# Distance tables at the start, modulation blocks read by early attention, gate's projection ahead of the value projection

## The chip, the cores and the metric

The kernel runs on the 8 cores of one Trainium2 chip, two dies of four cores each. Each core computes 128 of the 1024 output rows, so the cores share no results, only the memory that holds the weights. The metric is the device time in microseconds (us) of the slowest core, the median of several executions.

A core has five engines with a queue of instructions each, in order within a queue, and joined by semaphores: TensorE (PE, matmul), VectorE (DVE), ScalarE (ACT), GpSimd (POOL) and SyncE (SP), which here only issues DMAs.

## What is computed

One decoder layer on x (1024 x 1024, float32) with a condition vector c. Shortened:

```python
mod = silu(c) @ w_mod + b_mod                     # six rows of 1024
sh_m, sc_m, ga_m, sh_f, sc_f, ga_f = split(mod, 6)
h = rmsnorm(x, g_pre_mix) * (1 + sc_m) + sh_m
u_conv, q, kv, gl = split(h @ w_in)
y_conv = rmsnorm(short_conv_mixer(u_conv, conv_w), g_conv_out)
k_cmp, v_cmp, k_sel, v_sel, k_win, v_win = split(kv, 6)
gates = sigmoid(gl)
y_attn = nsa_mixer(q, ..., gates)  # per head: softmax(q k * scale - slope * distance) v,
                                   # over compressed, selected and window keys, weighed by gates
y = concat(y_conv, rmsnorm(y_attn, g_attn_out)) @ w_out
x = x + ga_m * rmsnorm(y, g_post_mix)
h = rmsnorm(x, g_pre_ffn) * (1 + sc_f) + sh_f
f = (silu(h @ w_gate) * (h @ w_up)) @ w_down      # w_gate, w_up 1024 x 2816
x = x + ga_f * rmsnorm(f, g_post_ffn)
```

## The kernel before

Weights come in blocks of 1 MB (128 x 2048 float32), in the order of the list `STREAM`, through 12 places of SBUF. SP issues one block after another and ahead of each waits until its place is free (`RAW_BEFORE` says whose place it takes); a block that waits holds back all behind it. The kinds are:

- `m01`: modulation for the first norm; `a`: the weights of the first pass, loaded beside it.
- `kw` and `v`: projections of window keys (with the 24 gate columns) and of values. `wc1`: compression. `q`, `c`, `wo`: query, convolution, output.
- `m25`: sixteen blocks of the other four modulation rows. Each is read by two DVE steps of 1024 columns (`mod_later`). Blocks 0 to 7 give shift and scale of the second norm, 8 to 11 are summed into `macc_kv` (the gate row ga_m), 12 to 15 into `macc_own` (ga_f). `row_sums` then adds up the 128 partitions of such a tile by a matmul with ones.
- `gu`, `dn`: gate and up projection in 22 blocks, down projection in 12.

A matmul with float32 accuracy is three matmuls of rounded parts (`three`, L1238 to L1240): ACT rounds a block to its high part (`split_hi`, L677), DVE subtracts it for the low part (`split_lo`, L920), in three places for high parts.

The stages, in PE's order, with core 7's times:

1. **Start and first pass**, to 73.5 us. x is normed and transposed; for each of eight column tiles k, DVE forms the modulation (`mod_first`, L928), ACT scales and rounds h, DVE takes the low part (L980), and PE multiplies by `a`. POOL takes the roots, then makes three distance tables (`dist_win`, `dist_cmp`, `dist_sel`, from `iota`, `affine_select` and the padding masks `padm`, `padc`) between its copies of h (`hown`).
2. **Projections** `ITEMS`: two of window keys, eight of values, then gate, each into one of two PSUM banks in turn; a bank comes free when DVE has taken the low part of what stood in it (`it_free`). `MODS_BESIDE` says how many modulation steps DVE has done after each item.
3. **Compression** (L1336), then four query tiles (L1357).
4. **Attention**: `ORDER` is a list of slots, laid out by hand. S are score matmuls, R the DVE step that adds distances, K the twelve convolution tiles (L1357), T/H/L/V transposes, rounding and products with v, D modulation steps in the slots of `DSLOTS`, X/XL the splits of the first two `gu` blocks, Y the output projection.
5. **FFN**: second norm, transposes, with `WARM` extra matmuls while PE would stand; gate and up by five chunks of 512 and one of 256, transposes of the product (L1509); then down. In the down part DVE reads `m25` blocks 14 and 15 (L959) and PE takes the row sums of `macc_own` (L1347).

## Time and profile before

| | us |
|---|---|
| median of 3 runs | 338.68 (336.64 to 351.14) |
| profiled execution, its own time | 337.03 |
| its span on the slowest core (core 7) | 335.2 |
| spans of cores 0 to 7 | 328.7, 333.6, 334.2, 330.1, 333.1, 328.7, 334.5, 335.2 |
| PE busy on core 7 | 300.8 (90%) |
| DVE, ACT, POOL busy | 245.6, 183.0, 84.5 |
| DMA | 84.40 MB, mean 252 GB/s |

The span runs from the first to the last instruction of a core; the time has 1.8 us around it. A matmul's busy time is counted to its modelled end, so PE's 90% is not 90% of what it could do. All times below are of one profiled execution.

### The profile page before, as it was taken

To read this page: it belongs to the slowest core of one execution; us is meant where nothing else is said; L and a number is where in the kernel's file an instruction comes from. 1 tells how busy PE (TensorE), PEld (TensorE's weight loads), DVE (VectorE), ACT (ScalarE), POOL (GpSimd) and SP (SyncE) were. 2 spreads that over 40 slices of the span, in tenths; PEclk is the share of its full clock that TensorE was granted. 3 is DMA by queue.
4 is the path that set the end of the run, shared out by engine and by line. 5 is a ranking of instruction groups with operands and counts; after the bars stand their busy time and mean duration, and the time that the engine had idled before them with its cause. 6 is when DMAs were issued, how large, how long until landed. Compare 5 with 4: busy or idle time off the path is not lost.

```text
span 335.2 us, 4498 instructions; the slowest of 8 cores (328.7 to 335.2 us)
## 1 busy us (share of the span) xinstructions
PE 300.8 (90%) x1646; PEld 246.3 (73%) x1646; DVE 245.6 (73%) x400; ACT 183.0 (55%) x285; POOL 84.5 (25%) x132
## 2 busy tenths in 40 slices
PE   4676997999999969989999899869999999799993
PEld 1234876889999959889889665338788888678782
DVE  0569999529888134778889979563898998789942
ACT  3576553547641532444558673366787777565530
POOL 1569764020001000896664320310000000000001
PEclk9996997999998989999999999979999999988886
DMA  6899999730993099999993015298999999999601
GB/s 170 304 345 328 338 323 335 264 127 0 299 309 147 13 299 358 344 340 339 347 342 130 3 53 197 74 307 270 354 335 354 346 341 357 339 317 349 208 0 63
DMA packets 14056, 84.40 MB, mean 252 GB/s; under 512 B 1745, under 2 KB 2897, under 8 KB 4946
## 3 DMA queue, kind: packets, MB, share of 16 engines
q1 hardware_dynamic: 13970, 84.11, 74.4%
q8 instruction: 13, 0.21, 0.2%
q14 instruction: 9, 0.07, 0.1%
q0 software_dynamic: 64, 0.01, 0.0%
HBM read 83.59 MB, written 0.52 MB: 251 GB/s over the span
## 4 chain that ended last, share of the span: by engine, by line
PE 61%; DVE 14%; DMA 10%; issue 4%; ACT 4%; POOL 2%; SPq 2%; DVEq 0%; POOLq 0%; ACTq 0%
PE ps L1238 14%; PE ps L1239 14%; PE ps L1240 14%; DMA raw<-in_c 7%; PE ps L1357 3%; DVE raw L928 3%; DMA xin<-in_x_ctx 3%; PE ps L1336 3%; PE ps L1421 3%; DVE hlo L980 2%; PE ps L1384 2%; DVE macc_own L959 2%; PE ps L1463 1%; PE ps L1347 1%; PE ps L1464 1%
## 5 line engine op out<-in xcount | busy, mean ns | idle before, releaser
L920 DVE TENSOR_TENSOR low<-raw,whi 128x2048 fp32r<-128x2048 f32 (+2 forms) x15 | 32.4, 2160 | 8.6 <-ACT whi L677 8.4
L1357 PE MATMUL ps<-hown,raw 128*128 128x130 f32 (+1 forms) x224 | 29.0, 286 | 3.8 <-DMA raw<-in_q 3.2
L677 ACT ACTIVATE whi<-raw 128x2048 fp32r<-128x2048 f32 (+2 forms) x15 | 27.2, 1810 | 9.3 <-PE ps L1240 9.3
L1357 PEld LDWEIGHTS ps<-hown,raw 128*128 128x128 f32 x224 | 27.9, 201 | 4.4 <-issue 4.0
L653 POOL TENSOR_SCALAR ms_own<-ms_half 128x1 f32<-128x1 f32 x2 | 0.6, 301 | 112.7 <-ACT osum L850 112.7
L823 ACT ACTIVATE pth<-ps 128x512 fp32r<-128x512 f32 (+2 forms) x32 | 17.2, 539 | 18.3 <-PE ps L1421 18.2
L1238 PE MATMUL ps<-whi,h2hi 128*128 128x512 f32 (+1 forms) x64 | 25.0, 391 | 0.0
L1238 PE MATMUL ps<-hhi,ahi 128*128 128x512 f32 x48 | 20.9, 435 | 4.3 <-DVE hlo L980 4.3
L1240 PE MATMUL ps<-whi,h2lo 128*128 128x512 f32 (+1 forms) x64 | 24.1, 377 | 0.0
L815 ACT ACTIVATE prob<-prob,smin 128x64 f32<-128x64 f32 (+2 forms) x24 | 18.4, 767 | 7.1 <-DVE smin L1103 7.1
L702 ACT ACTIVATE hn<-ps,sh,a 128x512 f32<-128x512 f32 x16 | 12.3, 772 | 17.9 <-issue 14.4
L1123 DVE TENSOR_TENSOR ptl<-ps,pth 128x512 fp32r<-128x512 f32 (+2 forms) x32 | 19.7, 618 | 2.3 <-ACT pth L823 2.0
L920 DVE TENSOR_TENSOR low<-raw,whi_kv 128x2048 fp32r<-128x2048 f32 x8 | 18.3, 2288 | 4.0 <-ACT whi_kv L677 4.0
L622 POOL TENSOR_SCALAR prob<-prob,wgt 128x64 f32<-128x64 f32 (+2 forms) x24 | 18.5, 786 | 9.7 <-DVE wgt L1117 9.7
L928 DVE CUSTOM_DVE_ANT_0 raw<-raw,cbs,vec 128x1024 f32<-128x1024 f32 x16 | 20.3, 1280 | 0.1
L928 DVE CUSTOM_DVE_ANT_0 raw<-raw,cbs,b 128x1024 f32<-128x1024 f32 x16 | 20.2, 1279 | 0.0
L1239 PE MATMUL ps<-hlo,ahi 128*128 128x512 f32 x48 | 20.1, 419 | 0.0
L1239 PE MATMUL ps<-low,h2hi 128*128 128x512 f32 (+1 forms) x56 | 20.1, 359 | 0.0
L1239 PE MATMUL ps<-low,hhi 128*128 128x256 f32 (+2 forms) x72 | 20.0, 278 | 0.0
L1240 PE MATMUL ps<-whi,hlo 128*128 128x256 f32 (+2 forms) x72 | 20.0, 278 | 0.0
L1240 PE MATMUL ps<-hhi,alow 128*128 128x512 f32 x48 | 19.9, 416 | 0.0
L1238 PE MATMUL ps<-whi,hhi 128*128 128x256 f32 (+2 forms) x72 | 19.9, 277 | 0.0
(243 smaller groups left out, 858.1 us busy)
## 6 DMA issues: line engine op xcount, KB each, us to landing
raw<-in_m SPq DMA_DIRECT2D x21, 1024.0 KB, 16.2
raw<-in_gu SPq DMA_DIRECT2D x12, 1024.0 KB, 16.1
raw<-in_dn SPq DMA_DIRECT2D x8, 1024.0 KB, 19.5
raw_kv<-in_gu SPq DMA_DIRECT2D x6, 1024.0 KB, 18.1
raw<-in_c SPq DMA_DIRECT2D x5, 1024.0 KB, 19.0
xin<-in_x_ctx SPq DMA_DIRECT2D x8, 512.0 KB, 10.9
raw_cmp<-in_gu SPq DMA_DIRECT2D x4, 1024.0 KB, 11.4
raw<-in_q SPq DMA_DIRECT2D x2, 1024.0 KB, 6.7
```

The lines of the kernel that those rows point to most:

```text
L622: r = nc.gpsimd.tensor_scalar(v, v, wgt[:, u % 2, s:s + 1], 1.0, ALU.mult, ALU.mult)
L677: nc.scalar.activation(hi_block(n), raw_block(n), ACT.Copy).then_inc(w_hi, 1)
L702: nc.scalar.activation(hn[:, p % 4, :], ps[:, B_T[p % 2], :], ACT.Identity, scale=a1[:, k:k + 1], bias=sh1[:, k:k + 1]).then_inc(hn_done, 1)
L815: nc.scalar.activation(v, v, ACT.Exp, bias=smin[:, u % 2, s:s + 1], scale=-1.0, accum_out=ssumexp[:, u % 2, s:s + 1]).then_inc(e_done, 1)
L823: nc.scalar.activation(pth[0:n_, m % NPB, 0:w], ps[0:n_, B_PT + m % NPT, 0:w], ACT.Copy).then_inc(pt_hi, 1)
L920: nc.vector.tensor_tensor(lo_block(n), raw_block(n), hi_block(n).bitcast(F32), ALU.subtract).then_inc(w_lo, 1)
L928: nc.vector.tensor_tensor_reduce(w, w, cbs[:], 1.0, init, ALU.mult, ALU.add, dst).then_inc(mod_acc, 1)
L1123: nc.vector.tensor_tensor(ptl[0:n_, m % NPB, 0:w], ps[0:n_, B_PT + m % NPT, 0:w], pth[0:n_, m % NPB, 0:w].bitcast(F32), ALU.subtract).then ...
L1238: nc.tensor.matmul(dst, shi, mhi, start=start, stop=False)
L1239: nc.tensor.matmul(dst, shi, mlo, start=False, stop=False)
L1240: return nc.tensor.matmul(dst, slo, mhi, start=False, stop=stop)
L1357: r = nc.tensor.matmul(dst, w[:, j % 2, k, :], hown[:, k, NCV - width:NCV], start=(k == 0), stop=(k == DT - 1))
```

## The change

- **Tables.** POOL makes the three tables first thing, while x is loaded, with its roots between; DVE forms the masks and adds them (`dist_ok`, `pad_ok`, `pad_in`). The first tile of x is now loaded ahead of `vec`.
- **Modulation.** `m25` 0 to 11 come ahead of the query blocks, 12 to 15 between the convolution blocks. DVE reads 24 of the 32 steps by the end of the value projection, two in the query stage, six in attention. None is left after. Row sums of `macc_own` are made while PE stands ahead of the FFN, in the place of two of the five extra matmuls.
- **Gate.** Its projection, and the ACT and DVE work on it, comes third, ahead of the eight value items; `kw`'s place is freed after the first value matmuls, and takes `m25` 8.

```diff
-STREAM += [("m25", _i, BLK, "mod") for _i in range(4)] + [("wc1", 0, BLK, "pe")]
-STREAM += [("m25", _i, BLK, "mod") for _i in range(4, 6)] + [("wc1", 1, BLK, "pe")]
-STREAM += [("m25", _i, BLK, "mod") for _i in range(6, 8)] + [("q", 0, BLK, "pe"), ("q", 1, BLK, "pe"),
-           ("c", 0, BLK, "pe")]
+STREAM += [("m25", _i, BLK, "mod") for _i in range(6)] + [("wc1", 0, BLK, "pe")]
+STREAM += [("m25", _i, BLK, "mod") for _i in range(6, 11)] + [("wc1", 1, BLK, "pe"), ("m25", 11, BLK, "mod")]
+STREAM += [("q", 0, BLK, "pe"), ("q", 1, BLK, "pe"), ("c", 0, BLK, "pe"), ("m25", 12, BLK, "mod")]
 for _i in range(1, 6):
     STREAM.append(("c", _i, BLK, "pe"))
-    if _i < 5:
-        STREAM.append(("m25", 7 + _i, BLK, "mod"))
+    if _i < 4:
+        STREAM.append(("m25", 12 + _i, BLK, "mod"))
...
-    if _i == 1:
-        STREAM += [("m25", 12, BLK, "mod"), ("m25", 13, BLK, "mod")]
...
-    if _i in GATE_AFTER:
-        STREAM.append(("m25", 14 + GATE_AFTER.index(_i), BLK, "mod"))
...
-ITEMS = [("kw", 0), ("kw", 1)] + [("v", t) for t in range(TT)] + [("gate", 0)] + [("q", j) for j in range(CT)]
+ITEMS = [("kw", 0), ("kw", 1), ("gate", 0)] + [("v", t) for t in range(TT)] + [("q", j) for j in range(CT)]
...
-DSLOTS = (-4, -3, -1, 0, 2, 3, 5, 6, 30, 32, 34, 36)
+MODS_GATE, LATE = 24, 26
+DSLOTS = (-4, -2, 0, 2, 4, 6)
...
-MODS_BESIDE = (2, 4, 5, 7, 8, 10, 11, 13, 14, 16)
+MODS_BESIDE = (10, 12, 12, 13, 14, 16, 17, 18, 20, 21, 22)
...
-        B_WARM, WARM, WARM_H2 = 7, 5, 2
-        B_MR = 2
+        B_WARM, WARM, B_WARM_H2, WARM_H2 = 2, 3, 0, 2
+        B_MR = 6
...
+            dve.wait_ge(pad_ok, 2)
+            nc.vector.tensor_scalar(padm[:], padm[:], vcol("tok0"), 0.0, ALU.add, ALU.is_lt).then_inc(pad_in, 1)
...
+            def table(dist, pad, nth):
+
+                dve.wait_ge(dist_ok, nth)
+                nc.vector.scalar_tensor_tensor(dist[:], pad, BIG, dist[:], ALU.mult, ALU.add).then_inc(tables, 1)
...
                 h_lo_chunk(k, 1)
+                if k >= DT - 2:
+                    mods_to(2 * (k - DT + 3))
             split_lo(AT["kw", 0])
+            mods_to(6)
             split_lo(AT["v", 0])
+            mods_to(8)
...
             for j in range(CT):
                 item_lo(("q", j))
+                if j in (1, 2):
+                    mods_to(MODS_GATE + j)
                 if j == 1:
                     dve.wait_ge(kc_hi, 1)
```

Three places show what the code's new order does to the queues. The first is POOL's queue. Before, at the start, the last roots of the first four tiles and then the first halves of the tables:

```order
L547 TENSOR_SCALAR ss<-ss 128x1 [waits x_sq]
L549 TENSOR_TENSOR rstd<-ss,half_neg 128x1 [waits x_ms]
L555 IOTA dist_sel 128x1024
L557 IOTA dist_win 128x640
L559 IOTA dist_cmp 128x64
L561 IOTA padm 128x1024
L563 IOTA padc 128x64
L565 IOTA nz 128x1
```

None of these six waits for anything, so they run when the roots are done. Later, in the first pass, the rest of them stands between the copies of h:

```order
L584 COPY hown<-hn 128x130 [waits hn_done] x3
L533 AFFINE_SELECT dist_win<-dist_win 128x640 [waits pchain]
L537 AFFINE_SELECT dist_win<-dist_win 128x640 [waits pchain]
L541 TENSOR_TENSOR dist_win<-dist_win,padm 128x640 [waits pchain]
L584 COPY hown<-hn 128x130 [waits hn_done]
L533 AFFINE_SELECT dist_cmp<-dist_cmp 128x64 [waits pchain]
L541 TENSOR_TENSOR dist_cmp<-dist_cmp,padc 128x64 [waits pchain]
L584 COPY hown<-hn 128x130 [waits hn_done]
L533 AFFINE_SELECT dist_sel<-dist_sel 128x1024 [waits pchain]
L541 TENSOR_TENSOR dist_sel<-dist_sel,padm 128x1024 [waits pchain]
L584 COPY hown<-hn 128x130 [waits hn_done] x3
```

Here POOL works on 640 or 1024 columns while DVE works on the low parts of h. POOL now, from its first instructions on:

```order
L524 MEMSET ones 128x128
L527 IOTA padm 128x1024
L527 IOTA padc 128x64
L527 IOTA dist_sel 128x1024
L531 AFFINE_SELECT dist_sel<-dist_sel 128x1024 [waits pchain]
L527 IOTA dist_win 128x640
L531 AFFINE_SELECT dist_win<-dist_win 128x640 [waits pchain]
L537 TENSOR_SCALAR ss<-ss 128x1 [waits x_sq]
L539 TENSOR_TENSOR rstd<-ss,half_neg 128x1 [waits x_ms]
L527 IOTA dist_cmp 128x64
L527 IOTA nz 128x1
```

The work on the tables has moved ahead of the first root and in between the roots; the additions and products with `padm` are gone from this queue, and eight copies of h stand there alone.

The second is SP's queue around the query blocks, before:

```order
L497 DMA raw<-in_m25 128x2048 [waits mod_acc] x2
L497 DMA raw<-in_q 128x2048 [waits mod_acc]
L497 DMA raw<-in_q 128x2048 [waits cmp_ps]
L497 DMA raw<-in_c 128x2048 [waits mod_acc]
L507 DMA cm<-in_gains 128x1024 [waits it_ps]
L508 DMA x1<-in_x_ctx 128x1024
L497 DMA raw<-in_c 128x2048 [waits w_done]
L497 DMA raw<-in_m25 128x2048 [waits w_done]
L497 DMA raw_cmp<-in_c 128x2048 [waits cmp_ps]
L497 DMA raw_cmp<-in_m25 128x2048 [waits cmp_ps]
L497 DMA raw<-in_c 128x2048 [waits mod_acc]
```

There the first query block waits for a modulation step, and the second for the end of the compression. SP now:

```order
L494 DMA raw<-in_wc1 128x2048 [waits mod_acc]
L494 DMA raw<-in_m25 128x2048 [waits mod_acc]
L494 DMA raw<-in_q 128x2048 [waits w_done]
L494 DMA raw<-in_q 128x2048 [waits mod_acc]
L494 DMA raw<-in_c 128x2048 [waits mod_acc]
L504 DMA cm<-in_gains 128x1024 [waits it_ps]
L505 DMA x1<-in_x_ctx 128x1024
L494 DMA raw<-in_m25 128x2048 [waits mod_acc]
L494 DMA raw<-in_c 128x2048 [waits cmp_ps]
L494 DMA raw<-in_m25 128x2048 [waits mod_acc]
L494 DMA raw_cmp<-in_c 128x2048 [waits cmp_ps]
L494 DMA raw_cmp<-in_m25 128x2048 [waits cmp_ps]
```

The first query block takes the value block's place (`w_done`), free when the compression begins, and the second stands right behind. The row after `cm` and `x1` is `m25` 12; with it 5 MB are issued from the first query block on.

The third is DVE in the query stage: low parts of q, and between them those of the compressed keys and values (KS and VC, by `kc_ok`, which PE's first score matmul waits for). Before, from the second query tile on:

```order
L1044 SCALAR_TENSOR_TENSOR qlo<-ps,qhi 64x128 x3
L1067 TENSOR_TENSOR KS<-ps,KS 64x2x64 [waits kc_hi]
L1070 TENSOR_TENSOR VC<-ps,VC 64x2x64
L1044 SCALAR_TENSOR_TENSOR qlo<-ps,qhi 64x128 [waits it_hi]
L1044 SCALAR_TENSOR_TENSOR qlo<-ps,qhi 64x128 x3
L1044 SCALAR_TENSOR_TENSOR qlo<-ps,qhi 64x128 [waits it_hi]
L1044 SCALAR_TENSOR_TENSOR qlo<-ps,qhi 64x128 x3
L1103 ISA prob,smin<-ps,dist_cmp 128x64 [waits s_ps,gate_ok]
```

Nothing here waits for a block of weights. DVE now, from the same place:

```order
L1053 SCALAR_TENSOR_TENSOR qlo<-ps,qhi 64x128 x3
L940 SCALAR_TENSOR_TENSOR macc_own<-raw,siluc,macc_own 128x1024 [waits mod_acc,raw_in5,brow_in1]
L1075 TENSOR_TENSOR KS<-ps,KS 64x2x64 [waits kc_hi]
L1078 TENSOR_TENSOR VC<-ps,VC 64x2x64
L1053 SCALAR_TENSOR_TENSOR qlo<-ps,qhi 64x128 [waits it_hi]
L1053 SCALAR_TENSOR_TENSOR qlo<-ps,qhi 64x128 x3
L940 SCALAR_TENSOR_TENSOR macc_own<-raw,siluc,macc_own 128x1024 [waits mod_acc]
L1053 SCALAR_TENSOR_TENSOR qlo<-ps,qhi 64x128 [waits it_hi]
L1053 SCALAR_TENSOR_TENSOR qlo<-ps,qhi 64x128 x3
L1111 ISA prob,smin<-ps,dist_cmp 128x64 [waits s_ps,gate_ok]
```

A modulation step that waits for `m25` 12 (`raw_in5`) stands ahead of KS and VC, and a second one ahead of the last low parts.

## Rows read from the trace of the kernel before

**Rows 1.** Slowest core: span and mean granted TensorE clock
```profile
core 7: 335.2 us, clock 0.944
```

**Rows 2.** Timeline of VectorE, core 7: start us, us, line, operation, count
```profile
50.66 3.44 DVE L980 TENSOR_TENSOR hlo<-hn,hhi 128x512 fp32r<-128x512 f32 x2
```

**Rows 3.** Timeline of GpSimd, core 7, same stretch
```profile
50.34 2.61 POOL L541 TENSOR_TENSOR dist_sel<-dist_sel,padm 128x1024 f32<-128x1024 f32 x1
```

**Rows 4.** Timeline of TensorE, core 7; in brackets idle before it and releaser
```profile
46.47 0.47 PE L1238 MATMUL ps<-hhi,ahi 128*128 128x512 f32 x1 [0.57 <-DVE hlo L980]
...
53.64 0.47 PE L1238 MATMUL ps<-hhi,ahi 128*128 128x512 f32 x1 [1.97 <-DVE hlo L980]
...
73.48 0.30 PE L1238 MATMUL ps<-hhi,whi 128*128 128x320 f32 x1
```

**Rows 5.** Stretches of core 7: busy us; then granted clock, DMA, GB/s
```profile
54.00:58.00 4.00, 4.00 (x13) 3.20 (x12) 3.97 (x9) 0.51 (x2) 0.25 (x1) 0.63 0.97 336
104.00:110.00 6.00, 6.00 (x40) 6.00 (x41) 5.42 (x10) 0.19 (x1) 1.44 (x2) 0.72 0.14 55
298.00:310.00 12.00, 11.70 (x45) 9.16 (x44) 11.70 (x8) 6.43 (x4) 0.00 (x0) 0.81 1.00 346
```

**Rows 6.** Timeline of VectorE, core 7, start of the projections
```profile
78.16 0.99 DVE L1017 TENSOR_TENSOR KS<-ps,KS 64x320 fp32r<-64x320 f32 x2 [0.23 <-ACT KS L756]
79.18 1.28 DVE L928 CUSTOM_DVE_ANT_0 raw<-raw,cbs,vec 128x1024 f32<-128x1024 f32 x1
```

**Rows 7.** Timeline of TensorE, core 7: values, gate, compression, first matmul of each
```profile
80.50 0.22 PE L1238 MATMUL ps<-whi,hhi 128*128 128x128 f32 x1
...
102.92 0.18 PE L1238 MATMUL ps<-whi,hhi 128*128 128x24 f32 x1
...
105.52 0.69 PE L1336 MATMUL ps<-cin,raw_hn 128*128 128x129 f32 x4
```

**Rows 8.** Weight loads issued at 114.6 and 118.3 us: time to landing
```profile
DMA to landing us min/median/max: 7.2/7.2/7.2
...
L497 SPq DMA_DIRECT2D raw<-in_m x1: 596/596/596, 118.3 to 118.3; - x1
DMA to landing us min/median/max: 16.2/16.2/16.2
```

**Rows 9.** Timeline of TensorE, core 7: first score, convolution tiles 7 and 12
```profile
127.06 0.28 PE L1402 MATMUL ps<-KS,qhi 128*128 128x64 f32 x1
...
144.25 0.46 PE L1357 MATMUL ps<-hown,raw 128*128 128x130 f32 x2 [0.62 <-DMA raw<-in_c]
...
160.70 1.95 PE L1357 MATMUL ps<-hown,raw 128*128 128x130 f32 x16
```

**Rows 10.** Timeline of TensorE, core 2: conv tile 12
```profile
162.51 1.95 PE L1357 MATMUL ps<-hown,raw 128*128 128x130 f32 x16
```

**Rows 11.** Timeline of VectorE, core 7, end of attention
```profile
207.06 2.67 DVE L959 SCALAR_TENSOR_TENSOR macc_own<-raw,siluc,macc_own 128x1024 f32<-128x1024 f32 x2
```

**Rows 12.** Timeline of TensorE, core 7, end of attention
```profile
212.89 0.33 PE L1483 MATMUL ps<-ident,ob 128*128 128x128 f32 x1 [0.77 <-DVE ob L1158]
```

**Rows 13.** Timeline of TensorE, core 7: down part, row sums, last matmul
```profile
292.01 0.44 PE L1509 MATMUL ps<-ident,aa 128*128 128x128 f32 x2 [2.28 <-DVE aa L1211]
...
313.09 2.27 PE L1347 MATMUL ps<-macc_own,ones 128*128 128x512 f32 x4
...
329.11 0.43 PE L1240 MATMUL ps<-whi,alo 128*128 128x512 f32 x1
```

**Rows 14.** Timeline of ScalarE, core 7: splits that wait for TensorE
```profile
249.52 1.92 ACT L677 ACTIVATE whi<-raw 128x2048 fp32r<-128x2048 f32 x1 [0.80 <-PE ps L1240]
252.24 1.92 ACT L677 ACTIVATE whi_kv<-raw 128x2048 fp32r<-128x2048 f32 x1 [0.80 <-PE ps L1240]
...
318.61 1.92 ACT L677 ACTIVATE whi_kv<-raw 128x2048 fp32r<-128x2048 f32 x1 [3.34 <-PE ps L1240]
321.76 1.06 ACT L677 ACTIVATE whi<-raw 128x1024 fp32r<-128x1024 f32 x1 [1.23 <-PE ps L1240]
```

More of the change, by code:

```diff
@@ L209, in attention_order @@
         put(MR0 + 2 * hf + 1, "MV", 2, hf)
-    for i in range(16, 28):
-        put(DSLOTS[i - 16], "D", i // 2, i % 2)
+    for i in range(LATE, 2 * 16):
+        put(DSLOTS[i - LATE], "D", i // 2, i % 2)
     for i in range(2):
@@ L467, in _ @@
         def _(sp):
+            sp.dma_start(xin[:, 0, :], dram["x_ctx"][0]).then_inc(x_in[0], 16)
             sp.dma_start(vec[:], dram["vec"]).then_inc(vec_in, 16)
             sp.dma_start(raw_hn[0:1, 0:D], dram["crow"]).then_inc(crow_in, 16)
-            for t in range(4):
+            for t in range(1, 4):
                 sp.dma_start(xin[:, t, :], dram["x_ctx"][t]).then_inc(x_in[t], 16)
@@ L780, in _ @@
                        for hf in range(2) for g in range(N_KV)])
-            for n, it in enumerate(ITEMS[:2 + TT]):
+            for n, it in enumerate(ITEMS[:3 + TT]):
                 item_hi(it)
-                more.pop(0)()
+                if it[0] != "gate":
+                    more.pop(0)()
                 if n < 2:
@@ L795, in _ @@
                                      bias=pb[:, kv:kv + 1]).then_inc(gelu_ok, 1)
-            item_hi(("gate", 0))
             for j in range(CT):
@@ L985, in _ @@
             nc.vector.tensor_scalar(b2[:], vcol("b_sc2"), 1.0, None, ALU.add).then_inc(b1_ok, 1)
-            for t in range(4):
-                x_scale(t)
+            dve.wait_ge(pad_ok, 2)
+            nc.vector.tensor_scalar(padm[:], padm[:], vcol("tok0"), 0.0, ALU.add, ALU.is_lt).then_inc(pad_in, 1)
+            nc.vector.tensor_scalar(padc[:], padc[:], vcol("tok0"), 0.0, ALU.add, ALU.is_lt).then_inc(pad_in, 1)
+            def table(dist, pad, nth):
+                dve.wait_ge(dist_ok, nth)
+                nc.vector.scalar_tensor_tensor(dist[:], pad, BIG, dist[:], ALU.mult, ALU.add).then_inc(tables, 1)
+            dve.wait_ge(pad_in, 2)
+            table(dist_sel, padm[:], 1)
+            x_scale(0)
+            x_scale(1)
+            table(dist_win, padm[:, WIN0:], 2)
+            table(dist_cmp, padc[:], 3)
+            x_scale(2)
+            x_scale(3)
             dve.wait_ge(b1_ok, 2)
@@ L1184, in _ @@
                                         ).then_inc(h2_lo, 1)
+            for hf in range(2):
+                row_sums(1, hf, B_MR + hf, 3 + hf)
             def a_lo_part(c):
@@ L1311, in _ @@
                 r.then_inc(it_ps, 1)
+            bank = item_start(("gate", 0))
+            toks = slice(OWN0, SEQ)
+            for k in range(DT):
+                r = three(bank[:, 0:NG], hhi[:, k, toks], hlo[:, k, toks], khi[:, k, P:], klo[:, k, P:], k == 0,
+                          k == DT - 1)
+            r.then_inc(it_ps, 1)
             pe.wait_ge(w_lo, NTH[nv] + 1)
@@ L1320, in _ @@
                               k == 0, k == DT - 1)
+                    if (t, k) == (0, 0):
+                        r.then_inc(w_done, 1)
                 r.then_inc(it_ps, 1)
-            bank = item_start(("gate", 0))
-            toks = slice(OWN0, SEQ)
-            for k in range(DT):
-                r = three(bank[:, 0:NG], hhi[:, k, toks], hlo[:, k, toks], khi[:, k, P:], klo[:, k, P:], k == 0,
-                          k == DT - 1)
-            r.then_inc(it_ps, 1)
             pe.wait_ge(cin_ok, 8)
@@ L1489, in _ @@
                 out_block(i, (CT - 1,))
+            for hf in range(2):
+                row_sums(3, hf, B_MR + hf)
             for _i in range(WARM):
@@ L1500, in _ @@
             for _i in range(WARM_H2):
-                nc.tensor.matmul(ps[:, B_WARM, :], ident[:], hown[:, 0:HALF // P, 0:P], start=True, stop=True)
+                nc.tensor.matmul(ps[:, B_WARM_H2, :], ident[:], hown[:, 0:HALF // P, 0:P], start=True, stop=True)
             def a_transpose(c):
@@ L1530, in _ @@
             for i, (s, k0, nk) in enumerate(DN):
-                if i == GATE_SUM:
-                    pe.wait_ge(silu_ok, len(CHUNKS))
-                    pe.wait_ge(a_ok, len(CHUNKS))
-                    for hf in range(2):
-                        row_sums(3, hf, B_MR + hf)
                 n = AT["dn", i]
```

109 lines of the change are left out of this document (45 added, 64 removed).

## The prediction

> **What bounds the kernel now.** I read the spans of the cores first, then the timelines of PE and of the engines it waits for, stage by stage, on core 7, which sets the end with 335.2 us [rows 1]. The profiled execution took 337.03 us, 1.65 less than the median of 338.68; I make the sum against 337.03. PE is the bound nearly everywhere, so what counts is where PE waits or runs slowly.
>
> In the first pass PE waits for the low part of h, 0.57 us at 46.5 and 1.97 us at 53.6 [rows 4]. The pair of subtractions that it waits for took 3.44 us [rows 2]. That is 1024 columns, for which DVE needs 1.2 us elsewhere (a modulation step of 1024 columns took 1.28, overlap included [rows 6]). Over just this time POOL ran its 2.61 us addition of the mask [rows 3]. After the wait the granted clock was 0.63 over 4 us, a mix of 2.4 and 1.2 GHz [rows 5]. In the projections PE runs from 80.5 through gate (102.92) to the compression (105.52) without a wait [rows 7], but after gate's 24-column matmuls the granted clock was 0.72 over 6 us [rows 5]. Attention begins at 127.06; of its twelve convolution tiles the seventh waited 0.62 us for its weights, and the twelfth started at 160.70 [rows 9], on core 2 at 162.51 [rows 10]. At the end of attention DVE is on the path with two modulation steps of 2.67 us [rows 11], though PE waits only 0.77 us, since it has output matmuls of its own to do [rows 12]. In the gate and up projections splits come every 2.72 us and wait for PE [rows 14]: PE sets the pace, not the DMA. In the down part the pace is 3.15 us, at a granted clock of 0.81 [rows 14, 5].
>
> **First pass: -4.6 us.** Removed from POOL: two mask products, three additions, four selections. The two waits go (2.54 us). With the second goes the slow clock behind it, 4 us x 0.37 = 1.5. That is 4.0; I add 0.6, an estimate from the same slowing, for DVE operations ahead of this stretch that shared their time with POOL's table work. Bounds: 0, if the low parts are late for another reason, and -5.5. What comes to DVE (two mask operations and three additions, together about 2800 columns, at 1.2 us per 1024 some 3.3 us) lies where DVE waits for x to arrive and for its roots; without that cover it would cost up to 3.3. POOL's work lies under the same loads. What is late next is PE itself: its queue of a pass has then no gap. The projections start at 73.5 - 4.6 = 68.9.
>
> **Modulation steps ahead of the key items, and the banks: +1.6 us.** DVE now does two more steps (2.4 us) between the low part of the value weights and that of the first key item, and two more before the second. Counted from the first key matmul (73.48 [rows 4]): the low part of the first item ended at 5.7 (78.16 + 0.99 [rows 6]), now at some 7.8, with 0.3 of waiting gone. PE finishes both key items at 7.0 (80.50 - 73.48 [rows 7]), and gate needs the first bank: PE waits 0.8. Gate takes 2.6 (105.52 - 102.92 [rows 7]), to 10.4. The first value item needs the second bank, which DVE frees at 7.8 + 2.4 + 1.0 = 11.2: 0.8 again. Then eight value items, 22.4 (102.92 - 80.50 [rows 7]): the compression starts at 33.6, before at 32.0 (105.52 - 73.48). From below this can be 0, if DVE gets ahead; from above 3.
>
> **Clock after gate: +1.6 us.** On core 7 the slow clock after gate's narrow matmuls cost 6 us x 0.28 = 1.7 [rows 5], all in the compression. Now it falls on the value items and makes the compression later, and what the compression gains is not got back, because attention no longer starts by it (next). Bounds 0 and 2.
>
> **Start of attention: +0.3 us.** The new wait is DVE's, for `m25` 12 in the query stage. Behind it on DVE stand KS and VC, and PE's first score matmul waits for them. `m25` 12 completes the 5 MB issued when the compression starts. Before, `m25` 8 stood just so, behind 4 MB from the second query block on: issued at 118.35, landed 16.2 us later at 134.5, that is 19.9 us after the query block's issue at 114.63 [rows 8]. So it lands 19.9 us after the compression starts; a step of 1.28 and the two small subtractions of 0.3 each follow, and the first score matmul comes at 21.8. Before it came at 127.06 - 105.52 = 21.5, held there by the late second query block. The wait for that block goes, and this one takes its place: PE is through with the compression and the queries some 5 us earlier and stands. Bounds: -3 if DMAs from an idle queue land sooner, +3 if the slow clock after such a stand reaches the first tiles.
>
> **Convolution tiles: -1.1 us.** The weights of the seventh tile are the tenth MB in the new queue, five behind `m25` 12. A MB takes 3.2 us between landings (19.9 less the first 7.2, over 4 MB), so they land 19.9 + 5 x 3.2 = 35.9 us after the compression's start. PE wants them at 21.8 + 144.25 - 127.06 - 1.1 = 37.9. They are there, by 2 us. The wait of 0.62 and a like one of 0.48 ahead of it go. Six modulation steps stand beside these tiles where eight did; DVE had gaps there, so nothing. The twelfth tile then starts at 160.7 - 4.6 + 1.6 + 1.6 + 0.3 - 1.1 = 158.5.
>
> **End of attention: -0.8 us.** Four steps of about 1.25 us leave DVE, but PE waited 0.77 us [rows 12]; behind that its own output matmuls end the time. The extra matmuls ahead of the FFN are replaced by row sums of nearly the same length: 0. Earlier loads of `gu` and the 4 MB fewer in the FFN: 0, since PE sets that pace.
>
> **Down part: -2.6 us.** From 292.01 to 329.11 [rows 13], eleven blocks' worth in 37.1 us. At 3.15 us a block it is 34.7. The rest is the row sums, 2.27 [rows 13], and what DVE's four steps delay. Both go; a remainder of 0.2 for the first transposes stays.
>
> **Sum.** -4.6 + 1.6 + 1.6 + 0.3 - 1.1 - 0.8 - 2.6 = -5.6: 337.03 - 5.6 = 331.4 us.
>
> **Rivals.**
>
> *The slow clock of the down part comes earlier (slower than before).* Core 7 ran at 0.81 from about 295 to the end [rows 5]. If it begins with the FFN, at some 221 us of the new kernel, 65 us that I count at the pace of 2.72 go at 3.15 [rows 14], 0.158 more for each: +10, 341.5 us. Against 338.68 it decides when the slow clock holds 46 us more (7.3 / 0.158) than I count, so from about 240 on. For it: the cores come closer together, and the matmuls of the FFN closer too. Against it: on core 7 the same dense stretch from 228 to 290 ran at full clock. The Trainium skill (TensorE: Matmul & The Clock Gate, on the peak-current limiter) says that a die goes to 13/16 of the clock once three of its cores run dense matmuls; 13/16 is 0.8125, so the trace agrees with the size, and by that rule alone this rival would be the forecast. Chance 0.12.
>
> *No core has the slow clock at the end.* Then core 7's down part takes 11 x 2.72 = 29.9 and not 34.7, and its time falls to 326.6. Core 2, with 334.2, is next; it starts its twelfth tile 1.8 us later than core 7 [rows 10], and with the like gains (2.2 there, 0.8, and 4.3 in the down part at full clock) it ends the kernel at 334.2 - 7.3 + 1.8 = 328.7. Chance 0.18.
>
> *The wait for `m25` 12 eats the start.* Where DMA is slower, as core 2's late tile suggests, and the clock stays low after the stand, both upper ends hold (+3 and some): 331.4 + 3.5 = 335. Chance 0.16.
>
> *The tables were not what held the low parts.* ACT or the loads hold them too, and of the 4.6 nothing comes: 336.0. For it: DVE must also wait for ACT's rounding of `a`. Against: the 3.44 us is the operation itself, not a wait ahead of it. Chance 0.08.
>
> **How the numbers follow.** The forecast has 0.42, the rest (0.04) is what I have not thought of. The forecast with its bounds is 329.5 to 333.5. A range of 327.5 to 337 takes in all but the earlier slow clock. Two per cent, about what a measurement of this kernel can tell from no change, is 6.8 us: faster means below 331.9. More than half of the forecast's case lies there, and the second rival: 0.45. Slower by 2% is above 345.4, only the far end of the first rival and surprises: 0.06. Within 2%: 0.49.
>
> **What would show it.** The pair of subtractions before a pass takes 1.3 us, PE has no wait of over 0.3 us from the second tile on, and the key items start near 69. PE waits 0.8 us at gate and at the first value item. DVE stands for `raw<-in_m` between the second and third query tile, and PE stands about 5 us ahead of the first score matmul. The twelfth tile starts at 157 to 160 on all cores. The down part takes 35 us at 0.81 or 30.2 at full clock, with no idle of DVE's making. The sum would be wrong by a clock that differs in these stretches, or by a load that lands late behind SP's new waits.

## The result, and the profile after

The changed kernel is slower: 344.68 us median of 4 executions (340.33 to 345.03), the kernel before 337.66 (336.16 to 351.14). The ratio is 1.018, 95% interval 1.011 to 1.025. The forecast was 331.4, with a range of 327.5 to 337.0. On the chips used, many executions had one or more pairs of cores at a clock of 0.81 for much of attention and the FFN, which made them 10 us and more longer; the ratios leave these out where a kernel had enough others, and elsewhere I compare cores whose profile shows no such stretch.

The profiled execution took 340.33 us, 3.3 more than the profiled one of before, with no core below 333.9. The stages below are those of this execution. The other three executions took 344.5 to 345.03, their slowest cores at a mean clock of 0.912 to 0.929 where every core of the profiled one has 0.934 or more, so a part of the 1.8% may be that clock; how large a part is not shown. Two cores of the spans by core (which answer to [rows 1]):

```profile
core 1: 338.5 us, clock 0.939
core 7: 336.1 us, clock 0.944
```

Core 7 is 0.9 us longer than before, core 1, which was at full clock at the end in both profiles, 4.9. I took the start of each stage from the TensorE timelines of both kernels. In us, as change of each stage's length (the last column is the mean of all eight cores):

| stage | forecast | core 7 | core 1 | mean |
|---|---|---|---|---|
| to the first key matmul | -4.6 | -6.5 | -4.1 | -5.0 |
| key items, gate, values, to the compression | +3.2 | +10.8 | +11.4 | +11.0 |
| compression to the first score matmul | +0.3 | +1.3 | +4.8 | +4.2 |
| first score to the twelfth convolution tile | -1.1 | +1.9 | -2.7 | -1.1 |
| from there to the gate and up projections | -0.8 | -1.1 | -0.9 | -0.7 |
| gate and up | 0 | +0.7 | +0.1 | +0.5 |
| down part to the last matmul | -2.6 | -6.5 | -3.8 | -4.5 |
| sum | -5.6 | +0.6 | +4.9 | +4.4 |

The second line is the greater loss, and in the mean of the cores the third is one too, which core 7 hardly shows. The forecast was made for core 7 alone: the sum runs from +0.6 there to +8.4 on core 5, and the slowest core is now another.

**First pass.** VectorE's timeline of core 7 (start us, us, line, operation, count) has the pair of subtractions that took 3.44 us [rows 2] at 1.28:

```profile
52.40 1.28 DVE L961 TENSOR_TENSOR hlo<-hn,hhi 128x512 fp32r<-128x512 f32 x2
```

The kernel before had a second slow pair, at 39.32. Both slow pairs run beside a long addition of POOL's (this one beside 640 columns, the other beside 1024 [rows 3]), while the pair between them, beside POOL's work on 64 columns, took 1.41:

```profile
39.32 3.18 DVE L980 TENSOR_TENSOR hlo<-hn,hhi 128x512 fp32r<-128x512 f32 x2
45.52 1.41 DVE L980 TENSOR_TENSOR hlo<-hn,hhi 128x512 fp32r<-128x512 f32 x2
...
40.06 1.89 POOL L541 TENSOR_TENSOR dist_win<-dist_win,padm 128x640 f32<-128x640 f32 x1
```

In the changed kernel PE has no wait between 33.9 us and gate on this core, where it stood 0.57 and 1.97 us [rows 4]. The tables now lie before the first tiles; the addition of the longest one takes DVE 1.22 us, under the loads of x:

```profile
6.71 1.22 DVE L974 SCALAR_TENSOR_TENSOR dist_sel<-padm,dist_sel 128x1024 f32<-128x1024 f32 x1
```

**Projections.** TensorE's timeline of core 7: the first key matmul, the first of gate (24 columns), of the first value item (128 columns), of the fourth (256 columns), and of the compression. They answer to [rows 7] and the last row of [rows 4]:

```profile
67.01 0.30 PE L1241 MATMUL ps<-hhi,whi 128*128 128x320 f32 x1
...
74.95 0.28 PE L1241 MATMUL ps<-whi,hhi 128*128 128x24 f32 x1 [0.75 <-DVE KS L1026]
...
78.61 0.45 PE L1241 MATMUL ps<-whi,hhi 128*128 128x128 f32 x1
...
94.01 0.52 PE L1241 MATMUL ps<-whi,hhi 128*128 128x256 f32 x1
...
109.81 0.39 PE L1342 MATMUL ps<-cin,raw_hn 128*128 128x129 f32 x2
```

The wait of 0.75 us for the bank is the 0.8 of the forecast. But gate takes 3.7 us, not 2.6, and the eight value items 31.2 us (78.6 to 109.8) where they took 22.4 [rows 7]. The stretches of core 7 say why (busy us of PE, PEld, DVE, ACT and POOL with their counts, then the granted clock, DMA share, GB/s; before in [rows 5]):

```profile
54.00:58.00 4.00, 4.00 (x20) 3.23 (x19) 3.36 (x8) 2.80 (x5) 0.40 (x1) 1.00 1.01 330
74.00:80.00 6.00, 5.25 (x33) 5.06 (x31) 5.88 (x11) 4.86 (x9) 0.00 (x0) 0.72 1.00 345
80.00:86.00 6.00, 6.00 (x30) 6.00 (x29) 3.10 (x8) 1.48 (x3) 0.00 (x0) 0.50 0.89 288
86.00:92.00 6.00, 6.00 (x30) 6.00 (x30) 1.49 (x3) 1.48 (x3) 0.00 (x0) 0.50 0.93 302
92.00:98.00 6.00, 6.00 (x33) 6.00 (x33) 2.70 (x5) 1.46 (x3) 0.68 (x1) 0.58 0.51 182
98.00:104.00 6.00, 6.00 (x52) 6.00 (x52) 3.36 (x6) 2.55 (x7) 0.77 (x2) 1.00 0.53 178
```

The first stretch, 0.63 before, is at 1.00: the slow clock at this place of the first pass is gone. From 76.6 us, within gate, the clock is 0.50, that is 1.2 GHz, through all three items of 128 columns, though PE is busy 6.00 of 6.00 us there. It comes back at 97.1, 3.1 us after the first 256-column matmul. PE issues 30 matmuls in 6 us at half clock, and 52 at full clock. All eight cores show the same, with the clock back 3.1 to 4.5 us after the first 256-column matmul.

**Start of attention.** DVE stands 6.89 us (labelled issue; it waits for `m25` 12, whose load lands at 130.7, 20.9 us after the compression's start) between the second query tile and VC:

```profile
130.69 1.28 DVE L940 SCALAR_TENSOR_TENSOR macc_own<-raw,siluc,macc_own 128x1024 f32<-128x1024 f32 x1 [6.89 <-issue]
...
132.32 0.28 DVE L1078 TENSOR_TENSOR VC<-ps,VC 64x128 fp32r<-64x128 f32 x1
```

and PE for it:

```profile
132.66 0.42 PE L1408 MATMUL ps<-KS,qhi 128*128 128x64 f32 x1 [6.88 <-DVE VC L1078]
```

The first score matmul comes 22.9 us after the compression's start, forecast 21.8. On the other cores it is 21.2 to 24.6. What I had put down only as a bound came too: on core 7 the clock was 0.50 from 128 to 138 us, through the first tiles.

**Down part.** The first transposes and the last matmul of core 7, answering to [rows 13]:

```profile
299.13 0.44 PE L1516 MATMUL ps<-ident,aa 128*128 128x128 f32 x2 [2.28 <-DVE aa L1221]
...
329.74 0.39 PE L1243 MATMUL ps<-whi,alo 128*128 128x512 f32 x1
```

and two of ACT's splits, 2.72 us apart, where they were 3.15 apart [rows 14]:

```profile
320.70 1.92 ACT L658 ACTIVATE whi_kv<-raw_cmp 128x2048 fp32r<-128x2048 f32 x1 [0.80 <-PE ps L1243]
...
323.42 1.06 ACT L658 ACTIVATE whi<-raw 128x1024 fp32r<-128x1024 f32 x1 [0.80 <-PE ps L1243]
```

In this profile no core has the 0.81 clock, so the down part takes 30.6 us on core 7. Core 1, at 2.4 GHz in both, went from 34.4 to 30.6.

### The profile page after: what moved, and what is told of

Read it like the earlier page. It is cut to its first block, busy times and chain, and to the rows that moved or that the text cites. A ratio compares the mean times of both kernels' runs of the same rounds, so it can differ in the third digit from the quotient of the medians.

```text
span 338.5 us, 4488 instructions; the slowest of 8 cores (333.9 to 338.5 us)
## 1 busy us (share of the span) xinstructions
PE 300.4 (89%) x1642; PEld 248.9 (74%) x1642; DVE 241.7 (71%) x405; ACT 184.0 (54%) x286; POOL 67.0 (20%) x125
## 4 chain that ended last, share of the span: by engine, by line
PE 65%; DVE 10%; DMA 7%; ACT 6%; issue 6%; POOL 4%; SPq 2%; DVEq 0%; POOLq 0%; ACTq 0%
PE ps L1241 14%; PE ps L1243 14%; PE ps L1242 14%; PE ps L1363 5%; PE ps L1390 4%; DMA xin<-in_x_ctx 4%; DMA raw<-in_m 3%; PE ps L1427 3%; ACT whi L658 2%; DVE raw L909 2%; PE ps L1469 2%; PE ps L1254 2%; PE ps L1470 2%; DVE low L901 1%; PE ps L1408 1%
## 5 line engine op out<-in xcount | busy, mean ns | idle before, releaser
L901 DVE TENSOR_TENSOR low<-raw,whi 128x2048 fp32r<-128x2048 f32 (+2 forms) x15 | 31.3, 2088 | 9.9 <-ACT whi L658 9.9
L658 ACT ACTIVATE whi<-raw 128x2048 fp32r<-128x2048 f32 (+2 forms) x15 | 26.3, 1754 | 13.2 <-PE ps L1243 13.2
L1241 PE MATMUL ps<-whi,hhi 128*128 128x256 f32 (+2 forms) x72 | 24.4, 339 | 1.5 <-DVE KS L1026 1.5
L1408 PE MATMUL ps<-KS,qhi 128*128 128x512 f32 (+2 forms) x40 | 16.2, 415 | 9.5 <-DVE VC L1078 8.8
L1242 PE MATMUL ps<-low,hhi 128*128 128x256 f32 (+2 forms) x72 | 24.2, 336 | 0.0
L1243 PE MATMUL ps<-whi,hlo 128*128 128x256 f32 (+2 forms) x72 | 24.1, 335 | 0.0
L1241 PE MATMUL ps<-hhi,ahi 128*128 128x512 f32 x48 | 20.1, 420 | 2.5 <-DVE hlo L961 2.5
L1241 PEld LDWEIGHTS ps<-whi,hhi 128*128 128x128 f32 x72 | 18.1, 252 | 1.9 <-DVE KS L1026 1.0
L1242 PE MATMUL ps<-hlo,ahi 128*128 128x512 f32 x48 | 19.4, 405 | 0.0
## 6 DMA issues: line engine op xcount, KB each, us to landing
raw<-in_c SPq DMA_DIRECT2D x5, 1024.0 KB, 15.2
```

The source lines that it names most:

```text
L658: nc.scalar.activation(hi_block(n), raw_block(n), ACT.Copy).then_inc(w_hi, 1)
L901: nc.vector.tensor_tensor(lo_block(n), raw_block(n), hi_block(n).bitcast(F32), ALU.subtract).then_inc(w_lo, 1)
L1241: nc.tensor.matmul(dst, shi, mhi, start=start, stop=False)
L1242: nc.tensor.matmul(dst, shi, mlo, start=False, stop=False)
L1243: return nc.tensor.matmul(dst, slo, mhi, start=False, stop=stop)
L1408: nc.tensor.matmul(dst, qhi[:, HPU * u + h, :], KS[:, g, o:o + n_], start=True, stop=False)
```

## The experiments

G below is the theory that gate's narrow matmuls take the clock down and the 128-column ones behind them don't bring it back. All kernels start from the changed one unless said otherwise. The median that stands with a run covers all its executions. The other theories and the rivals (D, W, W2, M, Q) are named in the expectations.

**wide3.** The first three value items at 256 columns:

```diff
-                w = 2 * P if t >= TT - WIN_T else P
+                w = 2 * P if t >= TT - WIN_T or t < 3 else P
```

> The changed kernel, with the first three value items computed 256 columns wide as the other five are (the further 128 columns are left unread). Measured in the changed kernel, core 7: the granted clock falls to 0.50 during gate's 24-column matmuls, stays there through all three 128-column value items, and is back 3.1 us after the 256-column ones begin; the eight items take 31.2 us where the kernel before took 22.4. Theory G (gate's narrow matmuls take the clock down, and the 128-column matmuls behind them don't get it back): the clock is back some 3 us into the first value item, the eight items take 24.4 us (3.1 + 177 matmuls at 0.12), the compression starts 6.8 us earlier, at about 103, and the kernel takes 6 to 7 us less, about the time of the kernel before or 1% less. Rival D (the loads that now run beside these items keep the clock down; the DMA share is 0.9 there and was 0 to 0.5): the clock stays at 0.50 to about 97 and nothing is gained. Rival W (the stands of 0.7 and 0.4 us ahead of gate and of the first value item take it down): can't be told from G here.

Measured: ratio to before 0.997 (0.994 to 1.000), median 349.57. The compression starts at 103.5 to 105.2 us on the eight cores, expected 103, and at 108.8 to 111.7 in the changed kernel. Stretches of core 0, in the columns of above:

```profile
core 0 of [0, 1, 2, 3, 4, 5, 6, 7], span 346.8 us
86.00:92.00 6.00, 6.00 (x52) 6.00 (x52) 3.23 (x9) 2.96 (x6) 0.00 (x0) 1.00 0.97 273
150.00:170.00 20.00, 20.00 (x136) 18.86 (x134) 12.53 (x32) 7.66 (x19) 9.80 (x19) 0.81 0.78 249
250.00:270.00 20.00, 20.00 (x81) 16.71 (x81) 16.22 (x10) 13.04 (x10) 0.00 (x0) 0.81 0.99 326
```

The clock is back at 1.00 before 86 us. With the same loads beside the items, rival D falls. The second and third row belong to another matter: cores 0, 1, 6 and 7 went to 0.81 in attention and stayed there until 296 to 298.

**wide1.** Only the first item is wide (`or t < 1`).

> The changed kernel, with only the first value item 256 columns wide; the second and third stay at 128. Theory G with its second half (128 columns don't get the clock back, but don't lose it either, as in the kernel before, where they ran at full clock behind the key items): the clock is back some 3 us into the first item and stays, the eight items take 24.0 us. Rival (128-column matmuls lower the clock by themselves when loads run beside them): it falls again during the second or third item, and the eight items take 27 to 30 us.

Measured: ratio 0.997 (0.993 to 1.001), median 345.34. The compression starts at 102.3 to 105.3. Core 0:

```profile
core 0 of [0, 1, 2, 3, 4, 5, 6, 7], span 331.3 us
80.00:86.00 6.00, 6.00 (x34) 6.00 (x33) 3.20 (x9) 1.04 (x3) 0.00 (x0) 0.57 0.81 302
86.00:92.00 6.00, 6.00 (x55) 6.00 (x54) 3.50 (x7) 3.38 (x7) 0.00 (x0) 1.00 1.05 258
```

The mean of 0.57 is half clock and then full. The clock is back at 82.1 to 85.7 us, late in the wide item or within 0.4 us behind it, and stays full through the rest of the second and third item, at 128 columns, on all eight cores. So here 24 wide matmuls brought the clock back, and 128-column ones held it.

**gate152.** Gate's matmuls take the whole key block as moving operand:

```diff
-  r = three(bank[:, 0:NG], ..., khi[:, k, P:], klo[:, k, P:], ...
+  r = three(bank[:, 0:P + NG], ..., khi[:, k, :], klo[:, k, :], ...
```

> The changed kernel, with gate's matmuls 152 columns wide (the key block's 128 further columns are computed again and left unread) instead of 24. The two stands of PE ahead of gate (0.7 us) and of the first value item stay. Theory G: the clock stays at 1.00 through gate and all value items, which take 22.4 to 22.8 us, and the compression starts 8.5 us earlier, at about 101.5; the kernel takes about 8 us less. Rival W (the stands take the clock down): it falls to 0.50 as before this edit, and the value items take 31.2. Rival D (the loads beside the value items): the same 31.2.

Measured: median 353.53 of 4, no ratio; profiled 339.16. Theory G had eight cores keep the clock; four did. No core fell during gate. Four cores (0, 2, 4, 7) kept 2.4 GHz, started the compression at 101.2 to 102.8 and did their last matmul at 316.6 to 320.0. The other four fell to 0.50 at 80.5 to 81.9, inside the 128-column items, started it at 107.6 to 109.0 and ended at 327.6 to 331.3. Core 0, then core 1:

```profile
core 0 of [0, 1, 2, 3, 4, 5, 6, 7], span 322.7 us
80.00:86.00 6.00, 6.00 (x57) 6.00 (x55) 4.61 (x10) 2.96 (x6) 0.00 (x0) 1.00 1.01 304
86.00:92.00 6.00, 6.00 (x53) 6.00 (x53) 4.41 (x10) 3.10 (x7) 1.45 (x2) 1.00 1.01 298
...
core 1 of [0, 1, 2, 3, 4, 5, 6, 7], span 337.4 us
80.00:86.00 6.00, 6.00 (x33) 6.00 (x32) 3.09 (x8) 1.48 (x3) 0.00 (x0) 0.54 1.00 288
86.00:92.00 6.00, 6.00 (x30) 6.00 (x30) 1.49 (x3) 1.48 (x3) 0.00 (x0) 0.50 0.98 281
```

This is the price within one execution, on one program: in the mean of four cores against four, 6.3 us at the compression and 10.1 at the end. It also shows that G is too simple: the clock can be lost in the 128-column matmuls without narrow ones ahead of them. PE stood 0.74 to 0.75 us ahead of gate and again ahead of the first value item on all eight cores, so the stands alone don't tell the four from the others.

**nostand24 and nostand.** Is it the stands of PE ahead of gate and the first value item? Four modulation steps move behind the low parts of the key items, with gate at 24 and at 152 columns:

```diff
             split_lo(AT["kw", 0])
-            mods_to(6)
             split_lo(AT["v", 0])
-            mods_to(8)
...
-MODS_BESIDE = (10, 12, 12, 13, 14, 16, 17, 18, 20, 21, 22)
+MODS_BESIDE = (4, 7, 9, 11, 13, 15, 17, 19, 20, 21, 22)
```

> The changed kernel with its 24-column gate, and the four modulation steps ahead of the key items' low parts moved behind them, one or two per item, so that PE doesn't stand ahead of gate (0.75 us) nor ahead of the first value item (0.4 us). Nothing is left out. Theory G (the narrow matmuls are enough): the clock still falls to 0.50 during gate or just behind it on all cores and stays there through the 128-column value items. Rival W (the stands are needed): it stays at 1.00 on some or all cores.

> The kernel with the 152-column gate and the same move of modulation steps. With the 152-column gate alone, four cores kept the full clock through the value items (compression at 101.2 to 102.8) and four lost it 1.7 to 3 us into them (107.6 to 109.0). Theory W2 (128-column matmuls hold the clock only where no stand is beside them, as in the kernel before, where all eight cores kept it): all eight cores keep the full clock, and the compression starts at 100.5 to 102 on each. Rival L (128-column matmuls lose it now and then by themselves in this place, stand or not): some cores lose it again.

Measured: medians 349.87 and 349.78 of three each, no ratio; what counts is the one profile of each. With 24 columns all eight cores fall although PE stands nowhere ahead of the items (on core 0 it is busy 6.00 of 6.00 us in 74 to 80); the compression starts at 106.2 to 109.5. Core 0:

```profile
core 0 of [0, 1, 2, 3, 4, 5, 6, 7], span 331.8 us
80.00:86.00 6.00, 6.00 (x30) 6.00 (x30) 5.90 (x13) 1.82 (x5) 0.00 (x0) 0.50 0.63 201
86.00:92.00 6.00, 6.00 (x30) 6.00 (x30) 3.70 (x7) 1.48 (x3) 0.00 (x0) 0.50 1.04 321
```

With 152 columns all eight keep 1.00, and the compression starts at 100.2 to 102.8. Core 0:

```profile
core 0 of [0, 1, 2, 3, 4, 5, 6, 7], span 329.1 us
80.00:86.00 6.00, 5.05 (x44) 4.77 (x44) 5.90 (x13) 3.53 (x8) 0.00 (x0) 1.00 0.66 212
86.00:92.00 6.00, 6.00 (x53) 6.00 (x53) 6.00 (x13) 2.72 (x7) 0.00 (x0) 1.00 1.01 336
```

So in this place the narrow gate takes the clock down without the stands, and rival W is out as the cause. Over all kernels here with a 24-column gate between the key and value items (the changed one twice, wide3, wide1, late, nostand24) it did so on 48 cores of 48. Behind the 256-column items, where before and the tables kernels below have it, the same 24 matmuls took the clock down on six cores of eight in before and on none, three and two of eight in the tables kernels: narrow matmuls alone don't decide it. W2 gains by two later runs: with the 152-column gate and 128-column items, the clock stayed on 24 cores of 24 where the stands ahead were moved away (nostand, final, final_c), against four of eight in gate152. It is not proven: in nostand PE stood 0.52 and 0.43 us within the 128-column items (5.05 us busy of 6.00) and the clock stayed.

**late.** Block 12's steps go beside the convolution tiles:

```diff
-MODS_GATE, LATE = 24, 26
-DSLOTS = (-4, -2, 0, 2, 4, 6)
+MODS_GATE, LATE = 24, 24
+DSLOTS = (-4, -3, -1, 0, 2, 3, 5, 6)
...
-                if j in (1, 2):
-                    mods_to(MODS_GATE + j)
```

> The changed kernel, with the two modulation steps of block 12 moved from between the query items to beside the convolution tiles (eight steps there, as in the kernel before). Nothing is left out. Theory M (DVE's wait for block 12 holds the first score matmul for most of the 6.9 us that PE stands, and the stand lowers the clock of the first tiles): attention starts 5 to 6 us earlier counted from the compression's start (22.9 us on core 7, to about 17), the 4 to 10 us at half clock behind it shrink, the twelfth tile starts 6 to 8 us earlier, and the kernel takes that much less, unless a load takes over. Rival Q (the queue of loads holds the convolution tiles anyway): by 3.2 us a MB the eleventh tile's weights land 45.5 us after the compression's start, at about 155, so it would bind only if the tiles came over 10 us earlier; if it binds, PE waits for the tiles' weights and the gain is under 2 us. The low clock at gate is untouched.

Measured: median 354.96. The ratio that was formed, 1.056 (1.050 to 1.062), sets executions with two pairs of cores at 0.81 against ones of before without, and says nothing of the edit; so I read cores 0 to 5 of the profile, which had no such stretch. Attention starts 15.0 to 15.2 us after the compression on seven of the eight cores and 16.8 on one (21.2 to 24.6 before the edit). The stretch at half clock behind it lasts 0 to 6.8 us, where it was 6.8 to 10.3. On cores 0 to 5 the twelfth tile starts at 161.8 to 167.5, where it started at 166.4 to 171.0, and the last matmul comes 6.1 us earlier in the mean. TensorE of core 1: first score matmul, and the first of three waits of 1.0 to 1.3 us for a tile's weights, which are new:

```profile
126.00 0.28 PE L1406 MATMUL ps<-KS,qhi 128*128 128x64 f32 x1
...
132.43 0.38 PE L1361 MATMUL ps<-hown,raw 128*128 128x130 f32 x1 [1.30 <-DMA raw<-in_c]
```

Theory M holds. Of the 8 us by which attention is earlier, 5 arrive at the twelfth tile; waits for weights like these take most of the rest (5.8 us in one wait on core 0).

**tables.** The part on the distance tables alone, put on the kernel before (POOL's and DVE's hunks of the diff on `dist_*`, `padm` and `padc`; nothing of the load order).

> The kernel before, with the part of the change on the distance tables alone: masks and additions on DVE ahead of the first tiles, POOL's selections ahead of them too, nothing of POOL's between the tiles. Theory F (the prediction's first step: POOL's table work held the low parts of h): the key items start 4 to 5.5 us earlier than before (72.2 us in the mean of the cores), near 67.5 as in the whole change, and the time falls by about as much, 3 to 5 us. Rival (the earlier load of x's first tile and the earlier modulation blocks did it in the whole change): the key items stay near 72. Rival (the gain is lost again at the start of attention, where the query block's load ends last): the key items come earlier, the first score matmul does not, and the time falls by under 1 us.

Run three times (tables, tables_b, tables_c). In the first run (median 339.79 against 345.31, no ratio) the key items start at 67.5 in the mean of the cores, 4.7 earlier than before, and nothing of it is lost at attention, which starts at 117.1 in the mean, before at 123.2. That is 6.0 us, more than the first pass gave. x's first tile and the modulation blocks load in the old order here, so they are out as the reason.

> The kernel before with the tables part alone, once more, on the same chip as the others. Its cores that stayed at 2.4 GHz ended 5.5 us earlier than those of before (325.6 against 331 in the mean): by the first-pass theory 0.98 to 0.985 of before. If the 0.81 clock comes with the FFN on more cores than before, the time is that of before, 1.0.

> The tables part alone on the kernel before. Its cores at 2.4 GHz ended at 322 to 328. Half-clock theory alone: 0.98 to 0.985 of before. If the 0.81 clock comes with every gain: 1.0.

tables_c gave the clean comparison: **0.983 of before, 95% interval 0.980 to 0.987**, median 331.30 against 336.73. Its slowest and its fastest core:

```profile
core 5: 329.6 us, clock 0.964
core 7: 322.5 us, clock 0.989
```

tables_b: median 341.02 against 346.70. The profile of the first run shows what the forecast's first rival was about. The same stretch of the gate and up projections, on core 0 and core 6:

```profile
core 0 of [0, 1, 2, 3, 4, 5, 6, 7], span 334.7 us
250.00:270.00 20.00, 20.00 (x80) 16.65 (x79) 15.78 (x10) 13.50 (x11) 0.00 (x0) 0.81 1.00 344
...
core 6 of [0, 1, 2, 3, 4, 5, 6, 7], span 323.1 us
250.00:270.00 20.00, 20.00 (x94) 16.55 (x93) 18.54 (x12) 14.93 (x12) 0.00 (x0) 1.00 1.00 343
```

The slow clock began with the FFN there, on six cores. Core 0 took 55.3 us from its first to its last transposes of `aa`, core 6 48.6: 1.14 times.

**after_b.** The changed kernel again, beside the following two.

> The changed kernel itself once more, on the same chip as the others: 1.01 to 1.02 of before, with the value items at half clock on all cores in its profile.

Measured: median 357.21 against 346.70 for before on the same chip, 1.03 where 1.01 to 1.02 was expected; all its executions had the 0.81 clock, and no ratio was formed. In its profile the granted clock is 0.50 from 80 to 92 us as in the first, and its cores without the 0.81 clock end at 336 to 340.

**best, final.** The edits together: best is gate at 152, all value items at 256, and late; final is nostand and late.

> The changed kernel with three edits at once: gate 152 columns wide, the first three value items 256 columns wide, and block 12's steps beside the convolution tiles. The further columns are left unread. If the clock at gate and the wait for block 12 are the whole loss: no core is at half clock between 67 and the end of the queries, the compression starts at 101.5 to 102.5 on every core, the first score matmul 15 to 17 us behind it (22.9 in the changed kernel), and the last matmul comes 10 to 13 us earlier than in the changed kernel, at about 318 to 320 (before 323 to 329). If the loads' queue then binds (eleventh tile's weights 45.5 us after the compression's start, at 147), PE waits in the convolution tiles and 3 to 5 us of that are lost. If the denser matmuls bring the clock of 0.81 to more cores and from attention on, those cores end at 330 or later and the time is no better than before.

> The kernel with gate at 152 columns, all value items at 256 and block 12's steps beside the tiles once more, for a comparison on one chip. Its one undisturbed execution took 328.73, where the kernel before takes 335 to 337 on such: 0.98 of before.

> The changed kernel with gate at 152 columns, the modulation steps moved off the path ahead of gate and the first value item, and block 12's steps beside the convolution tiles (gate's further columns are left unread). Of the kernel with the first two of these edits all eight cores kept the full clock through the value items, with the compression at 100.2 to 102.8; block 12's move brought attention from 22.9 to 15 us behind the compression. If both add up: compression at 100 to 103, first score matmul at 116 to 119, last matmul at 315 to 319 on cores that stay at 2.4 GHz, where the kernel before has 323 to 328 and its tables part alone 317 to 322: the time is 2 to 3% below before. If the loads' queue binds behind attention's earlier start: the convolution tiles' end stays near 156 and the last matmul comes at 320 to 322, no better than the tables part alone.

> The mended version (gate at 152 columns, steps off the path ahead of gate, block 12's steps beside the tiles). In the run before this one its cores that stayed at 2.4 GHz ended at 320 to 324 where those of before end at 327 to 335. Half-clock theory alone: 0.97 to 0.98 of before. If the 0.81 clock comes with every gain: 1.0.

Measured, both twice: best 344.69 and 345.91, with before at 345.31 and 346.70 beside it; final 344.79 and 345.16, with before at 346.70 and 336.73. So neither is an improvement as it runs, and on the last chip final is 8 us slower by the medians. One execution of each was free of the 0.81 clock: 328.73 for best, and 328.07 for final in final_c, 0.974 of before's median there; a single one has no interval, and best's chip gave no execution of before without that clock. In the profile of best the compression starts at 101.8 to 103.4, attention 15.0 to 15.7 us behind it, and its two cores without the 0.81 clock do their last matmul at 314.1 and 320.5. final_c's profile is of that execution. Its quickest and slowest core, and core 7's wait in the convolution tiles:

```profile
core 0: 321.7 us, clock 0.978
core 6: 326.3 us, clock 0.963
```

```profile
126.20 0.58 PE L1359 MATMUL ps<-hown,raw 128*128 128x130 f32 x1 [4.30 <-DMA raw<-in_c]
```

The compression starts at 100.3 to 102.4, attention at 115.9 to 119.2, and the twelfth tile at 154.1 to 158.5, 155.6 in the mean (tables_c: 154.5): the queue of loads binds, as the second expectation of final had it, though the end comes earlier than it said. The last matmul comes at 315.6 to 320.0; for tables_c it is 316.4 to 323.5. On these two profiles the mended change is 2.6 us ahead of its tables part in the mean of the cores, but by the medians the 0.81 clock takes more than that back: 345.16 against 331.30 on one chip, where five of six executions of final had it and two of six of tables_c.

## Why the prediction was wrong

- **First pass, -4.6: right.** -5.0 in the mean of the cores in the whole change, -4.7 for the tables alone. POOL's work on the tables was what made the subtractions slow; which of its operations does it was not tried one by one.
- **Banks, +1.6: half.** 0.75 us ahead of gate on every core. The second wait, 0.8, was 0.8 on three cores and 0 to 0.4 on the others, where gate itself had become so slow that the bank was free.
- **Clock after gate, +1.6 with bounds 0 and 2: this is the step that failed.** It is +9.9 on core 7: 31.2 less 22.4 for the items, and 1.1 for gate. I took the cost of the slow stretch, 6 us x 0.28, from the compression behind gate [rows 5] and carried it to other matmuls; the bound of 2 had no other source. There the clock was back after 3.4 us (6 x 0.28 / 0.5), ahead of the 128-column items it stayed low for 20.5, until the 256-column ones. wide3, wide1 and nostand each undo it in their own way and bring the compression back to 100 to 105 us. The Trainium skill (TensorE: Matmul & The Clock Gate, Part 1) has activity release the throttle. The rows of the 256-column items agree: the clock came back in them. Those of the 128-column items do not: PE was busy without a gap for 15.4 us and stayed at 1.2 GHz.
- **Start of attention, +0.3: right in kind, too small, and the second step that failed.** The wait is where it was put, and the load landed 20.9 us after the compression's start, forecast 19.9. But core 7 was among the cores where attention had begun latest, 21.5 us after the compression; on the others it had begun 15.8 to 21.5 us after it, and the wait for `m25` 12 brings them all to 21.2 or more. In the mean that is +4.2, above the upper bound of 3, and late takes it away.
- **Convolution tiles, -1.1: right in the mean (-1.1), wrong on core 7.** The waits for weights went as forecast, but on core 7 the clock was low for the first 5.3 us, and PE waited 1.24 us for DVE at 151.1 where it had waited 0.35. -2.7 on core 1.
- **End of attention, -0.8: right** (-0.7 in the mean). **Gate and up, 0: right** within 0.5 in the mean, 1.2 at most.
- **Down part, -2.6: too small.** By the prediction's own working it would be -2.2 (37.1 less 34.7 and 0.2). At 2.4 GHz on both sides it is -3.8 (core 1): besides the row sums, 1.88 us there, waits of PE for DVE's split parts went (1.13 and 0.55 before, 0.31 after). About 2.7 of core 7's -6.5 is luck: the 0.81 clock, which the forecast counted in, was not there.

**The rivals.** The slower one, the 0.81 clock from the FFN on, did not make the loss of the profiled execution, which has no core in it. It is real all the same, and near its forecast price (0.158 per us forecast, 0.14 in tables). "No slow clock at the end" is what the profile shows, and under it the forecast was 328.7. "`m25` 12 eats the start" was also met, at about its size: 3.9 us more than forecast from the compression to the twelfth tile, in the mean. "The tables were not what held the low parts" fell. The greater loss, the value items, was in none of them.

## What to carry to other kernels

Before narrow matmuls are moved, look at what will follow them, not only at what followed them before: here a slow clock of 3.4 us became one of 20.5 by what came behind it. Columns computed for nothing can be cheaper than narrow ones: 72 matmuls at 256 columns instead of 128 cost 0.4 us at full clock and saved 6 at the compression. Price a change on more than the slowest core, since the next one may not have the same slack. And a change with several parts is best run part by part: here one part was worth 1.7%, and the rest took 3.5 (1.018 over 0.983, from different chips).
